# Down projection of an encoder layer: low parts and differences moved from GpSimd to VectorE, products in another order

## The chip, the cores and the metric

One core of one Trainium2 chip runs the whole program. The metric is the device time of one launch in microseconds, median over the runs.

## The reference, cut to what matters

```
h = RMSNorm(x); gu = h @ w_gate_up;  g, up = halves of gu
x = x + (silu(g) * up) @ w_down          # (1024 rows, 2816) @ (2816, 1024), float32
y = RMSNorm(x) * final_norm_g
```

The two request groups of 512 rows each have gone through mixing and cross attention before this. Here only the last product, `(silu(g) * up) @ w_down`, and the final norm matter. Everything is float32.

## The kernel before, in words

**Three products for one.** Every float32 operand is split in a rounded high part (`w_hi`, made by ScalarE with a copy to the rounded type) and a low part, whole minus high (`w_lo`, made by a subtraction). TensorE then multiplies high by high, low by high and high by low into the same PSUM tile (`three`, L1973 to L1977).

**Seven products for eight.** The down projection is computed as a 2x2x2 block product with seven block products, named P1 to P7. The left operand's blocks are activations (1408 by 512, transposed), and their combinations lie in DRAM (`a_mem`). The right operand's four blocks B11, B12, B21, B22 are quarters of `w_down`, kept in SBUF in `wd` (11 tiles of 128x512 each), and their combinations B12-B11, B22-(B12-B11), that minus B11, and B21 minus it are made in place in `wd`. The four output quarters x11, x12, x21, x22 (first digit: request group, second: half of the columns) are sums of products: P1 belongs to all four.

**A chunk.** Each block product is a sum over CHUNKS = 11 steps, so the stage has NW2 = 77 chunks, counted by w; i = w // 11 is the place of the product in `DOWN`, c = w % 11 the step. A chunk needs one activation tile `a_raw` (loaded from `a_mem` into 4 buffers by SyncE's queue, L704) and one weight tile of `wd`, each split in high and low, in a ring of RING = 6 slots: two slots per chunk, so three chunks deep. TensorE does 12 matmuls of 128x512 per chunk, three for each of the four row tiles.

**Who does what, in which order.** Every engine works through its own list:

- ScalarE (`down_hi`, L1305): for chunk w+3, as soon as chunk w has freed its two slots, the two high parts. It also copies P1's four PSUM tiles to `p1_t` (L1356), and does the squares and roots of the final norm (`last_root`, L1344, and L1367).
- GpSimd (`down_lo`, L876): the low part of each `a_raw` tile; besides that the 12 additions of `p1_t` to `x_res` (`add_p1`, L881) and the 11 differences for B21 (L895). After its last low part it multiplies four half rows by the gain (L906).
- VectorE (`down_weight`, L1866): the low part of each weight tile (L1401, a helper's line), three sorts of differences, 33 of them (L1874, L1878, L1882), 28 additions of PSUM tiles to `x_res` (`add_out`, L1922), and `last_norm` (L1912).
- SyncE's queue (L722 to L745): loads `a_raw`, `wd` (44 tiles of 256 KB), and `x_res`, which was spilled to `x_mem` before (`load_x`, 8 tiles of 512 KB), all in one queue. `load_wd` waits for the load eight places earlier in `WD_LOADS` (L714), and `load_a(w)` for the low part of chunk w-4.

**Banks.** Products use PSUM banks 0 to 3 or 4 to 7 (`first` in `down_tile`, L2476). P2, P5 and P4 start with `more`, that is on top of what lies in the bank. Before, P2 comes directly after P1 in banks 0 to 3, P5 directly after P6 there, and P4 directly after P7 in banks 4 to 7. So P2's first matmuls wait for ScalarE's copies of P1, P5's for VectorE's additions of P6 to `x_res`, P4's for those of P7.

**The end.** The last product's last three chunks run row tile by row tile (L2518 to L2525), so that the norm of the first rows starts before the last matmul; for that, chunk 75 has to be ready when chunk 74 starts.

## Time and profile before

| | |
|---|---|
| median of 3 runs | 1398.92 us (1398.33 to 1399.81) |
| the profiled execution | 1400.05 us, its span 1398.3 us |
| PE busy in the span | 1363.7 us (98%) |
| VectorE busy | 841.8 us (60%) |
| ScalarE busy | 672.2 us (48%) |
| GpSimd busy | 826.9 us (59%) |
| TensorE's granted clock, mean | 0.998 of full speed |

The profile's times are counted from the start of the span. A matmul's row has its start and its length; matmuls are pipelined, so the next one starts 0.23 us after, while the row is 0.39 us long. Brackets at the end of a row tell how long the engine was idle before it and who released it.

### The profile page before, as it was taken

How to read it: one execution, taken by the hardware profiler on the slowest of the kernel's cores; microseconds unless marked ns; L12 is line 12 of the kernel's file. 1: busy time of each engine (PE TensorE's matmuls, PEld its weight loads, DVE VectorE, ACT ScalarE, POOL GpSimd, SP SyncE). 2: the span in 40 equal slices, each digit the busy share in tenths (PEclk: the TensorE clock that was granted, in tenths of full speed). 3: DMA queues.
4: the chain of work that ended last, by engine and by line, in shares of the span. 5: the costliest groups of instructions: out<-in, count | busy, mean ns of one | idle time of the engine just before them, and what ended most of it. 6: DMA issues, size and time to landing. Idle time of an engine off the chain costs nothing.

```text
span 1398.3 us, 18103 instructions
## 1 busy us (share of the span) xinstructions
PE 1363.7 (98%) x6560; PEld 1139.0 (81%) x6560; DVE 841.8 (60%) x1036; ACT 672.2 (48%) x1252; POOL 826.9 (59%) x621
## 2 busy tenths in 40 slices
PE   8999999999999999999999999999999999999997
PEld 6977789888898777888887788888888888878776
DVE  3677547143457682641637875566566665498966
ACT  5577646445335873653546433333333233444355
POOL 4657858732445876694156755555555453477885
PEclk9999999999999999999999999999999999999999
DMA  8501154414322104362252142233332327863334
GB/s 282 161 27 35 31 180 144 151 38 136 104 61 83 46 8 143 123 188 83 61 183 89 60 151 98 98 110 109 114 103 93 113 84 242 307 218 113 83 99 158
DMA packets 101032, 164.65 MB, mean 118 GB/s; under 512 B 8784, under 2 KB 42960, under 8 KB 100944
## 3 DMA queue, kind: packets, MB, share of 16 engines
q1 hardware_dynamic: 100944, 163.49, 35.5%
q8 instruction: 53, 0.87, 0.3%
q14 instruction: 35, 0.29, 0.1%
HBM read 134.89 MB, written 28.57 MB: 117 GB/s over the span
## 4 chain that ended last, share of the span: by engine, by line
PE 84%; DVE 6%; POOL 5%; ACT 2%; issue 2%; DMA 1%; ACTq 0%; SPq 0%; DVEq 0%
PE ps L1975 26%; PE ps L1977 26%; PE ps L1976 26%; POOL w_lo L760 2%; PE ps L2132 1%; DMA a_raw<-a_mem 1%; PE ps L2160 1%; PE ps L2164 1%; PE ps L2161 1%; DVE w_lo L1401 1%; ACT junk L935 1%; DVE x_res L1513 1%; PE ps L2348 0%; DVE y_n L1480 0%; POOL h_lo_P L760 0%
## 5 line engine op out<-in xcount | busy, mean ns | idle before, releaser
L760 POOL TENSOR_TENSOR w_lo<-w_raw,w_hi 128x512 fp32r<-128x512 f32 (+2 forms) x236 | 307.5, 1319 | 219.4 <-ACT w_hi L913 218.9
L1975 PE MATMUL ps<-h_hi_P,w_hi 128*128 128x512 f32 x616 | 241.1, 391 | 4.3 <-issue 2.1
L1976 PE MATMUL ps<-h_lo_P,w_hi 128*128 128x512 f32 x616 | 240.4, 390 | 0.0
L1977 PE MATMUL ps<-h_hi_P,w_lo 128*128 128x512 f32 x616 | 240.3, 390 | 0.0
L913 ACT ACTIVATE w_hi<-w_raw 128x512 fp32r<-128x512 f32 (+2 forms) x236 | 140.5, 607 | 191.5 <-PE ps L1977 165.0
L760 POOL TENSOR_TENSOR w_lo<-w_sum,w_hi 128x512 fp32r<-128x512 f32 x88 | 118.5, 1350 | 115.8 <-ACT w_hi L913 115.8
L760 POOL TENSOR_TENSOR w_lo<-a_raw,w_hi 128x512 fp32r<-128x512 f32 x77 | 113.5, 1476 | 74.3 <-ACT w_hi L913 74.2
L1975 PE MATMUL ps<-w_hi,act_hi 128*128 128x512 f32 (+2 forms) x384 | 141.2, 368 | 2.0 <-POOL w_lo L760 1.5
L1975 PEld LDWEIGHTS ps<-h_hi_P,w_hi 128*128 128x128 f32 x616 | 116.0, 188 | 30.5 <-issue 4.1
L1976 PE MATMUL ps<-w_lo,act_hi 128*128 128x512 f32 (+2 forms) x384 | 139.9, 364 | 0.0
L1977 PE MATMUL ps<-w_hi,act_lo 128*128 128x512 f32 (+2 forms) x384 | 139.8, 364 | 0.0
L1977 PEld LDWEIGHTS ps<-h_hi_P,w_lo 128*128 128x128 f32 x616 | 116.1, 188 | 24.3
L1401 DVE TENSOR_TENSOR w_lo<-wd,w_hi 128x512 fp32r<-128x512 f32 x77 | 107.0, 1393 | 47.9 <-ACT w_hi L913 47.7
L1976 PEld LDWEIGHTS ps<-h_lo_P,w_hi 128*128 128x128 f32 x616 | 116.0, 188 | 23.9
L1975 PE MATMUL ps<-w_hi 128*128 128x512 f32 x308 | 121.1, 393 | 5.1 <-DVE w_lo L1401 3.2
L760 POOL TENSOR_TENSOR w_lo<-gu_raw,w_hi 128x512 fp32r<-128x512 f32 x58 | 87.7, 1513 | 63.0 <-ACT w_hi L913 61.9
L1977 PE MATMUL ps<-w_hi,w_lo 128*128 128x512 f32 x308 | 120.0, 390 | 0.0
L1976 PE MATMUL ps<-w_lo,w_hi 128*128 128x512 f32 x308 | 119.9, 389 | 0.0
L913 ACT ACTIVATE w_hi<-w_sum 128x512 fp32r<-128x512 f32 x88 | 54.5, 626 | 120.8 <-PE ps L1977 74.1
L913 ACT ACTIVATE w_hi<-a_raw 128x512 fp32r<-128x512 f32 x77 | 48.6, 632 | 119.3 <-PE ps L1977 110.2
L760 POOL TENSOR_TENSOR pt_lo<-prob,pt_hi 128x512 fp32r<-128x512 f32 x64 | 82.9, 1304 | 27.0 <-ACT pt_hi L913 26.8
L1975 PEld LDWEIGHTS ps<-w_hi,act_hi 128*128 128x128 f32 x384 | 72.1, 188 | 13.4 <-issue 3.3
(255 smaller groups left out, 3004.5 us busy)
## 6 DMA issues: line engine op xcount, KB each, us to landing
gu_raw<-in_w_gate_up SPq DMA_DIRECT2D x22, 1024.0 KB, 5.5
a_raw<-a_mem SPq DMA_DIRECT2D x77, 256.0 KB, 2.7
w_raw<-in_w_xkv SPq DMA_DIRECT2D x64, 256.0 KB, 3.3
a_mem<-down_sum SPq DMA_DIRECT2D x44, 256.0 KB, 2.6
wd<-in_w_down SPq DMA_DIRECT2D x44, 256.0 KB, 6.0
a_mem<-act_t SPq DMA_DIRECT2D x33, 256.0 KB, 2.2
w_raw<-in_w_out SPq DMA_DIRECT2D x32, 256.0 KB, 2.7
w_raw<-in_w_xq SPq DMA_DIRECT2D x32, 256.0 KB, 3.0
```

The costliest lines, as they stand in the source:

```text
L760: return nc.gpsimd.tensor_tensor(out, whole, hi.bitcast(F32), ALU.subtract)
L913: return nc.scalar.activation(out, in_, ACT.Copy)
L935: return nc.scalar.activation(junk, src, ACT.Square, scale=float(width) ** -0.5, accum_out=mean_sq[:, col:col + 1]).then_inc(squares.sem, 1)
L1401: return nc.vector.tensor_tensor(out, whole, hi.bitcast(F32), ALU.subtract)
L1513: nc.vector.tensor_tensor(o, bank(ten), o, ALU.add).then_inc(psum_free.sem, 1)
L1975: nc.tensor.matmul(out, s_hi, m_hi, start=start, stop=False, skip_group_check=more)
L1976: nc.tensor.matmul(out, s_hi, m_lo, start=False, stop=False, skip_group_check=more)
L1977: return nc.tensor.matmul(out, s_lo, m_hi, start=False, stop=stop, skip_group_check=more)
L2132: last = nc.tensor.matmul(ps[:, A_BANK + i, :], qt_hi[0:DQ, h % 2, t * P:(t + 1) * P], kt_hi[0:DQ, h % 2, :], start=True, stop=True)
L2160: nc.tensor.matmul(out, kt_hi[0:DQ, j, o], qt_lo[0:DQ, j, :], start=True, stop=False)
L2161: nc.tensor.matmul(out, kt_lo[0:DQ, j, o], qt_hi[0:DQ, j, :], start=False, stop=False)
L2164: nc.tensor.matmul(out, kt_hi[0:DQ + 1, j, o], qt_hi[0:DQ + 1, j, :], start=False, stop=True).then_inc(b_full.sem, 1)
```

## The change

It takes everything but the first three low parts (FIRST = 3) and the gain products at the end off GpSimd in this stage. VectorE makes the low part of the activation tile and of the weight tile of each chunk, and all four sorts of differences, with start chunks of their own (`B12_FROM` and so on: 17, 27, 38 and 58; before 22, 30, 44 and, on GpSimd, every second chunk from 47). P1 is added to x12, x21 and x22 straight from PSUM while P3 runs in the other four banks; the copy `p1_t` is gone. The order of the products is P1, P3, P2, P6, P7, P5, P4, and the products take banks 0 to 3 and 4 to 7 in turn: between two products in the same banks there is always a whole one in the others. `WD_LOADS` loads B11 and B22 first, then B21 and B12. The second group's `x_res` is reloaded at chunks 15 to 18 and not at 26 to 29. The roots of the first group's norm move from the sixth product to the last (c = 2 to 5), the half squares from c = 1 and 3 to c = 6 and 7, `last_norm` of the first group from c = 0 to 3 to c = 5 to 8.

```diff
-    WD_LOADS = ([(j, c) for j in range(2) for c in range(CHUNKS)]
-                + [(j, c) for c in range(CHUNKS) for j in (2, 3)])
+    WD_LOADS = ([(j, c) for j in (0, 2) for c in range(CHUNKS)]
+                + [(j, c) for c in range(CHUNKS) for j in (1, 3)])
-    DOWN = ("P1", "P2", "P3", "P6", "P5", "P7", "P4")
+    DOWN = ("P1", "P3", "P2", "P6", "P7", "P5", "P4")
+    FIRST = 3
...
                 if w >= 4:
-                    sp.wait_ge(w_ready.sem, w_ready.at(G, NV + w - 4 + 1))
+                    if w - 4 < FIRST:
+                        sp.wait_ge(w_ready.sem, w_ready.at(G, NV + w - 4 + 1))
+                    sp.wait_ge(wd_ready, w - 4 + 1)
...
-                if w == 26:
+                if w == CHUNKS + T:
                     sp.wait_ge(mult_done, 3 * CHUNKS)
-                if 26 <= w < 26 + T:
-                    load_x(1, w - 26)
+                if CHUNKS + T <= w < CHUNKS + 2 * T:
+                    load_x(1, w - CHUNKS - T)
...
-            for w in range(NW2):
+            for w in range(FIRST):
                 down_lo(w)
...
-                if i == 6 and c in (1, 3):
-                    for t in (c - 1, c):
-                        act.wait_ge(x22_done, t + 1)
+                if i == 6 and c in (T + 2, T + 3):
+                    for t in (2 * (c - T - 2), 2 * (c - T - 2) + 1):
+                        act.wait_ge(x22_p5, t + 1)
...
+            B12_FROM, B22_FROM, B11_FROM, B21_FROM = 2 * CHUNKS - 5, 3 * CHUNKS - 6, 4 * CHUNKS - 6, 5 * CHUNKS + 3
...
+                if 0 <= w - B21_FROM < CHUNKS:
+                    k = w - B21_FROM
+                    b11, b21, b22, b12 = parts(k)
+                    dve.wait_ge(b22_diff, k + 1)
+                    nc.vector.tensor_tensor(b21, b21, b22, ALU.subtract).then_inc(b21_diff, 1)
+                if w >= FIRST:
+                    dve.wait_ge(w_hi_done.sem, w_hi_done.at(G, n))
+                    sub(w_lo[:, (n - 1) % RING, :], a_raw[:, w % 4, :], w_hi[:, (n - 1) % RING, :])
                 dve.wait_ge(w_hi_done.sem, w_hi_done.at(G, n + 1))
                 sub(w_lo[:, n % RING, :], wd_tile(i, c), w_hi[:, n % RING, :]).then_inc(wd_ready, 1)
...
+                if i == 1 and 2 <= c < 2 + T:
+                    if c == 2:
+                        dve.wait_ge(x_back[0], 16 * T)
+                    add_out(0, c - 2, BANK, 0, p1_added)
+                if i == 1 and 2 + T <= c < 2 + 2 * T:
+                    if c == 2 + T:
+                        dve.wait_ge(x_back[1], 16 * T)
+                    add_out(0, c - 2, 0, 0, p1_added)
+                    add_out(0, c - 2, BANK, 0, p1_added)
...
-                if i == 6 and c < T:
-                    last_norm(c)
+                if i == 6 and 5 <= c < 5 + T:
+                    last_norm(c - 5)
...
-                first = T if p in ("P3", "P7", "P4") else 0
+                first = T if p in ("P3", "P6", "P5") else 0
                 more = p in ("P2", "P5", "P4")
                 if c == 0:
                     if p == "P2":
-                        pe.wait_ge(p1_out, t + 1)
+                        pe.wait_ge(p1_added, T + 2 * (t + 1))
                     if p == "P6":
-                        pe.wait_ge(x11_done, t + 1)
+                        pe.wait_ge(x12_p3, t + 1)
+                    if p == "P7":
+                        pe.wait_ge(x11_done, t + 1)
```

**SyncE's queue, chunks 14 to 18** (L705 and L704 load an activation tile, L717 and L716 weight tiles, L721 and L720 a tile of `x_res`). Before, the stretch from the last reload of the first group on:

```order
L716 DMA wd<-in_w_down 128x512 x3
L704 DMA a_raw<-a_mem 128x512
L720 DMA x_res<-x_mem 128x1024
L716 DMA wd<-in_w_down 128x512 x3
L704 DMA a_raw<-a_mem 128x512
L716 DMA wd<-in_w_down 128x512 x3
L704 DMA a_raw<-a_mem 128x512
```

Now:

```order
L717 DMA wd<-in_w_down 128x512 x3
L705 DMA a_raw<-a_mem 128x512
L721 DMA x_res<-x_mem 128x1024
L717 DMA wd<-in_w_down 128x512 x3
L705 DMA a_raw<-a_mem 128x512
L721 DMA x_res<-x_mem 128x1024
L717 DMA wd<-in_w_down 128x512 x3
L705 DMA a_raw<-a_mem 128x512
L721 DMA x_res<-x_mem 128x1024
```

The two stretches begin at chunk 14; in the new one the pattern goes on for chunks 17 and 18. Four loads of 512 KB stand between the activation tiles of chunks 15, 16, 17, 18 and 19, where before there were weight tiles alone.

**VectorE, chunks 17 to 19 of its loop** (L1923 is an addition from PSUM, L1859 the difference B12-B11, L1379 a low part):

```order
L1923 TENSOR_TENSOR x_res<-ps,x_res 128x512 x2
L1859 TENSOR_TENSOR wd<-wd 128x512
L1379 TENSOR_TENSOR w_lo<-a_raw,w_hi 128x512
L1379 TENSOR_TENSOR w_lo<-wd,w_hi 128x512
L1923 TENSOR_TENSOR x_res<-ps,x_res 128x512 x2
```

Four chunks in a row have five operations each on VectorE; before, the same stretch had one, the low part of the weight tile.

**VectorE, the last chunks** (L1398 is the product of `last_norm`). Before:

```order
L1401 TENSOR_TENSOR w_lo<-wd,w_hi 128x512
L1914 RECIPROCAL stats<-stats 128x1
L1420 SCALAR_TENSOR_TENSOR x_res<-x_res,stats,y_gain 128x1024
L1401 TENSOR_TENSOR w_lo<-wd,w_hi 128x512 x2
L1957 TENSOR_SCALAR stats<-stats 128x4
L1401 TENSOR_TENSOR w_lo<-wd,w_hi 128x512 x3
```

Now, up to the last low parts of the program:

```order
L1910 RECIPROCAL stats<-stats 128x1
L1398 SCALAR_TENSOR_TENSOR x_res<-x_res,stats,y_gain 128x1024
L1379 TENSOR_TENSOR w_lo<-a_raw,w_hi 128x512
L1379 TENSOR_TENSOR w_lo<-wd,w_hi 128x512
L1910 RECIPROCAL stats<-stats 128x1
L1398 SCALAR_TENSOR_TENSOR x_res<-x_res,stats,y_gain 128x1024
L1379 TENSOR_TENSOR w_lo<-a_raw,w_hi 128x512
L1379 TENSOR_TENSOR w_lo<-wd,w_hi 128x512
```

The products of `last_norm` stand between the low parts of the last three chunks. On GpSimd the four gain products (L906) follow at once on the low part of chunk 2, and wait only for their squares.

## Rows read from the trace of the kernel before

**Rows 1.** Timeline, PE: start us, length us, instruction; first chunk, second, last matmul

```profile
1172.87 0.39 PE L1975 MATMUL ps<-w_hi 128*128 128x512 f32 x1
...
1175.59 0.39 PE L1975 MATMUL ps<-w_hi 128*128 128x512 f32 x1
...
1390.75 0.39 PE L1977 MATMUL ps<-w_hi,w_lo 128*128 128x512 f32 x1
```

**Rows 2.** Timeline, PE: matmuls that started late, and one before such a one

```profile
1179.16 0.47 PE L1975 MATMUL ps<-w_hi 128*128 128x512 f32 x1 [0.69 <-DVE w_lo L1401]
...
1220.49 0.47 PE L1975 MATMUL ps<-w_hi 128*128 128x512 f32 x1 [0.28 <-DVE w_lo L1401]
...
1295.51 0.39 PE L1977 MATMUL ps<-w_hi,w_lo 128*128 128x512 f32 x1
1296.78 0.47 PE L1975 MATMUL ps<-w_hi 128*128 128x512 f32 x1 [0.88 <-DVE x_res L1927]
...
1319.52 0.47 PE L1975 MATMUL ps<-w_hi 128*128 128x512 f32 x1 [0.39 <-DVE w_lo L1401]
...
1360.66 0.47 PE L1975 MATMUL ps<-w_hi 128*128 128x512 f32 x1 [0.66 <-DVE x_res L1927]
...
1382.68 0.47 PE L1975 MATMUL ps<-w_hi 128*128 128x512 f32 x1
```

**Rows 3.** Timeline, VectorE and GpSimd with work waiting on both; last, GpSimd starting alone

```profile
1319.30 1.78 DVE L1882 TENSOR_TENSOR wd<-wd 128x512 f32<-128x512 f32 x1
1321.00 1.78 DVE L1401 TENSOR_TENSOR w_lo<-wd,w_hi 128x512 fp32r<-128x512 f32 x1
...
1320.48 1.75 POOL L760 TENSOR_TENSOR w_lo<-a_raw,w_hi 128x512 fp32r<-128x512 f32 x1
...
1383.41 1.30 POOL L760 TENSOR_TENSOR w_lo<-a_raw,w_hi 128x512 fp32r<-128x512 f32 x1 [1.43 <-ACT w_hi L913]
```

**Rows 4.** Timeline, VectorE with GpSimd idle or the operand in PSUM

```profile
1359.83 2.47 DVE L1927 TENSOR_TENSOR x_res<-ps,x_res 128x512 f32<-128x512 f32 x4
1362.23 0.67 DVE L1401 TENSOR_TENSOR w_lo<-wd,w_hi 128x512 fp32r<-128x512 f32 x1
```

**Rows 5.** Timeline, SyncE's queue: the load of chunk 17's activation tile

```profile
1212.29 0.38 SPq L704 DMA_DIRECT2D a_raw<-a_mem  x1
```

**Rows 6.** Timeline, ScalarE: the first high part of chunks 17, 18, 19, 20

```profile
1217.80 0.63 ACT L913 ACTIVATE w_hi<-a_raw 128x512 fp32r<-128x512 f32 x1 [4.56 <-DMA a_raw<-a_mem]
...
1219.73 0.63 ACT L913 ACTIVATE w_hi<-a_raw 128x512 fp32r<-128x512 f32 x1 [0.78 <-DMA a_raw<-a_mem]
...
1221.68 0.63 ACT L913 ACTIVATE w_hi<-a_raw 128x512 fp32r<-128x512 f32 x1 [0.80 <-DMA a_raw<-a_mem]
...
1224.65 0.63 ACT L913 ACTIVATE w_hi<-a_raw 128x512 fp32r<-128x512 f32 x1 [1.81 <-DMA a_raw<-a_mem]
```

**Rows 7.** Stretches: us, busy of PE, PEld, DVE, ACT, POOL, granted clock, DMA share, GB/s

```profile
1193.00:1199.00 6.00, 6.00 (x29) 4.95 (x28) 2.73 (x2) 2.83 (x5) 2.59 (x2) 1.00 1.00 376
...
1216.00:1222.00 6.00, 5.72 (x26) 4.45 (x25) 2.44 (x2) 2.62 (x5) 2.58 (x2) 1.00 0.89 298
```

**Rows 8.** Timeline, VectorE: the long products of the norm, without and with GpSimd

```profile
1369.42 1.28 DVE L1420 SCALAR_TENSOR_TENSOR x_res<-x_res,stats,y_gain 128x1024 f32<-128x1024 f32 x1
1370.62 1.79 DVE L1401 TENSOR_TENSOR w_lo<-wd,w_hi 128x512 fp32r<-128x512 f32 x1
...
1372.52 2.40 DVE L1420 SCALAR_TENSOR_TENSOR x_res<-x_res,stats,y_gain 128x1024 f32<-128x1024 f32 x1
```

**Rows 9.** Timeline, ScalarE: a chunk's first high part, and the end of a half square

```profile
1363.66 0.64 ACT L913 ACTIVATE w_hi<-a_raw 128x512 fp32r<-128x512 f32 x1 [2.48 <-PE ps L1977]
...
1365.24 0.19 ACT L1367 ACTIVATION_READ_ACCUMULATOR junk<-x_res 128x1 f32 x1
```

**Rows 10.** PE after a pause earlier in the program: timeline, then that stretch's row

```profile
784.94 0.62 PE L1975 MATMUL ps<-h_hi_P,w_hi 128*128 128x512 f32 x1 [1.86 <-issue]
...
785.00:788.50 3.50, 3.50 (x9) 2.72 (x10) 2.33 (x4) 2.21 (x3) 1.54 (x1) 0.51 0.78 266
```

More of the change, by code:

```diff
@@ L731, in _ @@
                 if w < 7 + CHUNKS:
-                    load_wd(1, w - 7)
+                    load_wd(2, w - 7)
                 if 14 <= w < 14 + CHUNKS:
-                    load_wd(2, w - 14)
+                    load_wd(1, w - 14)
                     load_wd(3, w - 14)
@@ L1352, in _ @@
                 i, c = divmod(w, CHUNKS)
-                if c == CHUNKS - 1 and DOWN[i] == "P1":
-                    for t in range(T):
-                        act.wait_ge(tile_full, T * i + t + 1)
-                        copy(p1_t[:, t, :], ps[:, t, :]).then_inc(p1_out, 1)
-                if i == 5 and 6 <= c < 6 + T:
-                    t = c - 6
+                if i == 6 and 2 <= c < 2 + T:
+                    t = c - 2
                     if t == 0:
@@ L1930, in _ @@
                 i, c = divmod(w, CHUNKS)
-                if i == 1 and c == CHUNKS - 1:
-                    dve.wait_ge(x_back[0], 16 * T)
-                if c == CHUNKS - 1 and i in (1, 2, 3, 5):
-                    for t in range(T):
-                        if i == 1:
-                            add_out(i, t, 0, 0, x11_done)
-                        if i == 2:
-                            dve.wait_ge(p1_added, t + 1)
-                            add_out(i, t, BANK, T, x12_p3)
-                        if i == 3:
-                            dve.wait_ge(p1_added, T + t + 1)
-                            add_out(i, T + t, 0, 0, x21_p6)
-                        if i == 5:
-                            dve.wait_ge(x22_p5, t + 1)
-                            add_out(i, T + t, BANK, T, x22_done)
@@ L1946, in _ @@
-                if i == 5 and c < T:
+                if i == 1 and 2 <= c < 2 + T:
[7 more added lines that the diff above has]
+                    add_out(0, c - 2, BANK, 0, p1_added)
+                t = c - 1
@@ new lines, in _ @@
+                if i == 2 and 0 <= t < T:
+                    dve.wait_ge(p1_added, t + 1)
+                    add_out(1, t, BANK, T, x12_p3)
+                if i == 3 and 0 <= t < T:
+                    add_out(2, t, 0, 0, x11_done)
+                if i == 4 and 0 <= t < T:
+                    dve.wait_ge(p1_added, T + 2 * t + 1)
+                    add_out(3, T + t, 0, T, x21_p6)
+                if i == 5 and 0 <= t < T:
+                    dve.wait_ge(p1_added, T + 2 * t + 2)
+                    add_out(4, T + t, BANK, 0, x22_done)
@@ L1955, in _ @@
-                if i == 6 and c == T + 1:
+                if i == 6 and 5 <= c < 5 + T:
+                    last_norm(c - 5)
+                if i == 6 and c == 2 * T + 1:
                     dve.wait_ge(squares.sem, squares.at(G, 3 * T))
@@ L2508, in wait_down @@
             def wait_down(w):
-                pe.wait_ge(w_ready.sem, w_ready.at(G, NV + w + 1))
+                if w < FIRST:
+                    pe.wait_ge(w_ready.sem, w_ready.at(G, NV + w + 1))
                 pe.wait_ge(wd_ready, w + 1)
```

58 lines of the change are left out of this document (22 added, 36 removed).

## The prediction

> **What bounds the kernel now.** I read the page first: TensorE is busy 98% of the span, so only its pauses can be won. Then its timeline in the down stage. A chunk of 12 matmuls takes 1175.59 - 1172.87 = 2.72 us, 0.227 us per matmul; the stage's 924 matmuls begin at 1172.87 and the last at 1390.75 [rows 1]. Without a pause that would be 923 x 0.2267 = 209.3 us; it is 217.9. **8.6 us of pauses** are all that this stage can give back.
>
> Where they are [rows 2]: the pair at 1295.51 and 1296.78 shows how to count. The distance is 1.27 us instead of 0.23, and the first matmul after a pause costs 0.08 more: 1.12 in all, which is the 0.88 in brackets plus 0.24. So counted:
>
> - 1179.16: 0.93, VectorE's low part of chunk 2 is late.
> - 1220.49 to 1244: 2.1, of which 0.52 at 1220.49 (chunk 17); the other three are of the same kind and lie between 1236 and 1244.
> - 1296.78 and 1360.66: 1.12 and 0.90, a product waits for the additions of the one before in its own banks.
> - 1316 to 1333: five, 1319.52 with 0.63 stands for them, 2.8 in all.
> - 1382.68: 0.25. The rest, 0.5, is spread thin.
>
> Why VectorE is late: when GpSimd and VectorE both have work, they take turns [rows 3]. VectorE's starts are 1.70 us apart, with one GpSimd operation between. Alone, a low part is followed 0.60 us later by the next operation and four additions from PSUM take 2.40 (1359.83 to 1362.23) [rows 4]. So one GpSimd operation takes 1.10 us from VectorE.
>
> **The change, part by part.** The sum is made against the profiled execution, 1400.05 us with a span of 1398.3; it lies 1.1 above the median of 1398.92, and I put the difference onto the median.
>
> *Low parts and differences without GpSimd.* VectorE gets 74 low parts, 11 differences and 12 additions more. Its list in the stage is 151 low parts, 44 differences and 40 additions, 235 x 0.60 = 141 us of 218, while GpSimd's turns of 1.10 us go. In a usual chunk VectorE has two to four operations, 1.2 to 2.4 us, below 2.72. The five pauses at 1316 to 1333 lie where both engines had three or four operations per two chunks in turn; now VectorE has four per chunk at most there: 2.8 won. At 1179 the last `down_sum` and the low part behind it no longer share with GpSimd, whose list ends at chunk 2: 1.1 us sooner, 0.93 won.
>
> *Banks in turn.* P2 waits for additions that are made during P3, up to c = 9; P6, P7, P5 and P4 for additions made at c = 1 to 4 of the product before, six chunks ahead: 1.12 + 0.90 won. The 4 ScalarE copies cost nothing before and win nothing. Sum so far: **-5.8**.
>
> *SyncE's gate.* `load_a(w)` now waits for both low parts of chunk w-4. The second ends about 1.16 (two high parts, the second starting 0.54 after the first) + 0.1 + 0.68 after the first high part began, 2.0 us in all; GpSimd's, 1.30 long when it starts alone [rows 3], ended at 0.7 + 1.3 = 2.0. Nothing.
>
> *The four reloads of `x_res` at chunks 15 to 18.* Here the queue is full already. Chunk 17's activation tile is issued only at 1212.29 [rows 5], behind weight tiles whose `load_wd` waits for earlier landings; its high part starts at 1217.80 after 4.56 us of waiting [rows 6]. TensorE was due at 1220.05 (its previous matmul began at 1219.82). Now two loads of 512 KB stand in front of it and push the landings that `load_wd` waits for. The price of one such load has no row of its own; it is bounded by the rates of full stretches, 376 and 298 GB/s [rows 7]: 1.4 and 1.8 us. I take 1.55, between them, as the tile's neighbourhood has both. Chunk 17's first high part: 1217.80 + 3.1 = 1220.9, its low parts 2.0 later, 1222.9: **2.85** late instead of 0.5. (All of SyncE's times and TensorE's move 0.93 earlier together, so I leave the shift out.) Chunks 18, 19 and 20 had high parts 1.93, 1.95 and 2.97 apart [rows 6]; one more reload each before 18 and 19 makes 3.5, 3.5, 2.97, over 2.72 by 0.75 + 0.8 + 0.25 = **1.8**. Then TensorE has no lead, and in VectorE's loop at chunks 17 to 20 there are five operations each, 3.0 us: 4 x 0.28 = **1.1**. Together 5.75, where there was 2.1: **+3.7**. Bounds: nothing at all, if TensorE's lead and the idle time of the queue take the loads up (then even the 2.1 goes), and 0.9 more, at 1.8 us a load.
>
> *The end.* ScalarE's half squares now come at c = 6 and 7, behind chunk 71's end, and GpSimd, idle since chunk 2, does its gain products at once. Count from the end of chunk 71. ScalarE's two high parts, then the square: it is done 1.8 us after the first high part began [rows 9], which begins 0.1 to 0.2 after the chunk's end, so GpSimd starts at 2.0. VectorE has just made the low parts of chunk 74 (2.2) and still needs, for chunks 75 and 76, twice 0.17 + 1.2 + 0.6 + 0.6 (reciprocal, long product: 1369.42 to 1370.62 [rows 8], two low parts): 5.1, without GpSimd done at 7.3. With it, each product waits its turn: the long one took 2.40 instead of 1.28 beside one GpSimd operation [rows 8], 1.12, which agrees with the 1.10. Four products: 4.4, done at 11.7. TensorE needs chunk 76 two chunks and four row tiles after 0, at 5.44 + 2.72 = 8.2. It is **3.5** late, where it was 0.25: **+3.2**. The Trainium skill, page SBUF — State Buffer, section Who interferes with whom, says that whichever of the two starts first keeps the shared port pair for its whole instruction. By that a GpSimd product would cost all of the 1.30 us of a GpSimd operation, and the end 4 x 0.2 = 0.8 more than I take; the rows show 1.10, and the sum goes by them. Lower bound nothing, if the products fall before or after the low parts.
>
> *ScalarE at c = 2 to 5.* It did squares and roots beside the high parts in the sixth product without a pause of TensorE; each fits in a chunk, and the table load with the first is worked off by c = 5. Nothing.
>
> **Sum: -5.8 + 3.7 + 3.2 = +1.1**, 1398.9 + 1.1 = **1400.0**. 0.2% is 2.8 us, about what a measurement can tell from no change.
>
> **Rivals.**
>
> - *The reloads cost nothing* and the low parts come in time at chunk 17. For: 298 GB/s in the later stretch against 376 in the earlier [rows 7] shows that the queue has some room there, which the loads may fill. Against: chunk 17 was late already [rows 2]. -5.8 - 2.1 + 3.2 = -4.7: 1394.2. Chance 0.17.
> - *The gain products cost nothing*, the reloads do: -5.8 + 3.7 - 0.25 = -2.4: 1396.5. Chance 0.12. Both cost nothing: -8.1: 1390.8. Chance 0.09.
> - *Slower: the clock falls in a new pause.* At 784.94 a matmul came after an idle 1.86 us, with shorter pauses just before, and the next 3.5 us ran at a granted 0.51, which is the level of 1.2 GHz; nine matmuls instead of some 15 [rows 10], 1.6 us lost. The pauses in the down stage, up to 0.88 us idle, left it at 2.4 GHz. The new ones would be 2.2 to 3.1 us idle at chunk 17 and some 2.3 at chunk 74. If it falls in both: +1.1 + 3.2, 1403.2. It decides from a pause above that of 784.94 on. The Trainium skill's page TensorE: Matmul & The Clock Gate, section HAM oscillation, tells that waits for transfers bring the clock down time and again; no run here shows that in this stage. Against: TensorE worked without a break for tens of us before each. Chance 0.17, most of it over 0.2%.
> - *Forecast*, 0.45, its own range 1398.5 to 1401.7 from the two bounds of the reload's price and a GpSimd product that takes 0.7 to 1.3 us.
>
> **How the numbers follow.** Faster by over 0.2% (below 1396.1): most of the first rival, both together, a third of the second: 0.29. Slower (above 1401.7): 0.17. Within: 0.54. The range leaves out 1390.8 and the far end of the slower case: 1392.5 to 1403.3.
>
> **What would show it right or wrong.** VectorE's low parts at 0.60 us spacing, no turns of 1.70 before chunk 71; no pause at a product's start and none at 1179; a pause of 2 to 3.5 us at chunk 17, with ScalarE's first high part waiting for `a_raw`, then three or four short ones; GpSimd's four products beside the last `last_norm`s and a pause of about 2.5 us at chunk 74. Wrong: no waits for `a_raw` near chunk 17, gain products after the last low part, or a new wait elsewhere, above all at the start of P2 or P6.

## The result, and the profile after

| | before | changed |
|---|---|---|
| median of 18 runs each | 1398.95 us (1397.89 to 1399.90) | 1401.72 us (1399.75 to 1404.34) |
| profiled execution, its span | 1400.05 us, 1398.3 us | 1401.99 us, 1400.2 us |
| TensorE in the down stage: first matmul, last matmul | 1172.87, 1390.75 | 1173.39, 1392.92 |
| the same, in us, of which pauses | 217.9, 8.6 | 219.5, 10.3 |
| from the last matmul's start to the end of the span | 7.55 us | 7.28 us |

The changed kernel takes 1.0018 times as long, 95% interval 1.0011 to 1.0025: slower by some 2.8 us, in the range and 1.7 us above the forecast of 1400.0.

The page first. Busy time of the engines, and the group of the down stage's first matmuls with what they waited for:

```profile
PE 1364.8 (97%) x6560; PEld 1142.3 (82%) x6560; DVE 834.9 (60%) x1133; ACT 670.1 (48%) x1248; POOL 680.3 (49%) x524
...
L1977 PE MATMUL ps<-w_hi 128*128 128x512 f32 x308 | 121.7, 395 | 6.1 <-DVE w_lo L1379 6.1
```

GpSimd lost 147 us of work, VectorE got 97 instructions more and still went from 841.8 to 834.9 us busy: an operation that waits for its turn is recorded as busy (a low part with 1.78 us beside GpSimd [rows 3], with 0.67 alone [rows 4]), so much of VectorE's work before was waiting. And all that the down stage's matmuls waited for is one thing, VectorE's low part, 6.1 us in all. The trace says that these are three waits. PE's timeline (start us, length us, instruction, idle before and releaser):

```profile
1219.40 0.39 PE L1979 MATMUL ps<-w_hi,w_lo 128*128 128x512 f32 x1
1221.13 0.50 PE L1977 MATMUL ps<-w_hi 128*128 128x512 f32 x1 [1.34 <-DVE w_lo L1379]
...
1223.77 0.39 PE L1979 MATMUL ps<-w_hi,w_lo 128*128 128x512 f32 x1
1226.44 0.50 PE L1977 MATMUL ps<-w_hi 128*128 128x512 f32 x1 [2.29 <-DVE w_lo L1379]
...
1227.38 0.63 PE L1977 MATMUL ps<-w_hi 128*128 128x512 f32 x1
1227.80 0.63 PE L1978 MATMUL ps<-w_lo,w_hi 128*128 128x512 f32 x1
...
1380.40 0.39 PE L1979 MATMUL ps<-w_hi,w_lo 128*128 128x512 f32 x1
1383.24 0.50 PE L1977 MATMUL ps<-w_hi 128*128 128x512 f32 x1 [2.46 <-DVE w_lo L1379]
```

Pauses at chunk 17 (1219.40 to 1221.13, 1.73 for 0.23, and 0.11 with the next matmul: 1.6 us), chunk 18 (2.6 us) and chunk 74 (2.7 us). Behind the second and the third, matmuls start 0.43 us apart instead of 0.23; the stretches say the same in their clock column, the one before the last two (us, busy of PE, PEld, DVE, ACT, POOL, granted clock, DMA share, GB/s). These stretches reach a little over the slow part at both ends:

```profile
1226.50:1230.40 3.90, 3.90 (x11) 3.06 (x12) 3.08 (x6) 1.77 (x4) 0.00 (x0) 0.58 1.05 389
1383.60:1387.60 4.00, 4.00 (x12) 3.16 (x11) 3.96 (x5) 0.00 (x0) 0.72 (x1) 0.57 0.32 131
```

TensorE worked there at the lower of its two levels, 1.2 GHz. Behind chunk 18's wait nine starts took 3.64 us (1227.03 to 1230.67) instead of 9 x 0.227 = 2.04, behind chunk 74's ten took 3.88 instead of 2.27: 1.6 us each time. The sum is 1.6 + 2.6 + 1.6 + 2.7 + 1.6 = 10.1 of the 10.3 us. Nothing else is left of [rows 2]: no pause at 1179, at the start of a product, or at 1316 to 1333.

This sum tells where the time is, not what the low clock costs. VectorE's list from chunk 19's low parts on, and TensorE's first matmul of chunk 23:

```profile
1228.41 0.69 DVE L1379 TENSOR_TENSOR w_lo<-a_raw,w_hi 128x512 fp32r<-128x512 f32 x1 [0.82 <-ACT w_hi L895]
...
1241.03 0.69 DVE L1379 TENSOR_TENSOR w_lo<-wd,w_hi 128x512 fp32r<-128x512 f32 x1
...
1241.78 0.48 PE L1977 MATMUL ps<-w_hi 128*128 128x512 f32 x1
```

From 1228.41 to chunk 23's low parts VectorE is never idle, with five operations and 3.0 us a chunk, and at 1241.78 TensorE is waiting for it again (0.1 us). So TensorE is there when VectorE's list lets it be, and the slow matmuls behind chunk 18 only filled time in which it would have waited: net they cost nothing. Behind chunk 74 it is different; the runs below whose clock stayed up there put the net price at 0.9 us.

Why chunks 17 and 18 are late, from ScalarE's first high parts of chunks 16 to 19 and SyncE's queue:

```profile
1213.64 0.63 ACT L895 ACTIVATE w_hi<-a_raw 128x512 fp32r<-128x512 f32 x1 [3.54 <-DMA a_raw<-a_mem]
...
1219.12 0.63 ACT L895 ACTIVATE w_hi<-a_raw 128x512 fp32r<-128x512 f32 x1 [4.33 <-DMA a_raw<-a_mem]
...
1224.43 0.63 ACT L895 ACTIVATE w_hi<-a_raw 128x512 fp32r<-128x512 f32 x1 [4.16 <-DMA a_raw<-a_mem]
...
1227.75 0.63 ACT L895 ACTIVATE w_hi<-a_raw 128x512 fp32r<-128x512 f32 x1 [2.17 <-DMA a_raw<-a_mem]
```

```profile
1206.97 0.38 SPq L705 DMA_DIRECT2D a_raw<-a_mem  x1
1207.40 0.43 SPq L721 DMA_DIRECT2D x_res<-x_mem  x1
1207.93 7.89 SPq L717 DMA_DIRECT2D wd<-in_w_down  x3
1215.91 0.38 SPq L705 DMA_DIRECT2D a_raw<-a_mem  x1
```

Chunk 17's tile is issued at 1215.91, 3.6 us later than in [rows 5], behind three weight tiles whose issues take 7.89 us, nearly all of it waiting for earlier landings. Meanwhile the queue ran almost dry: 72, 16 and 133 GB/s in the three microseconds from 1214 on. The stretches:

```profile
1204.00:1210.00 6.00, 6.00 (x28) 4.99 (x27) 2.97 (x5) 2.87 (x6) 0.00 (x0) 1.00 1.04 394
1210.00:1216.00 6.00, 6.00 (x28) 4.96 (x27) 3.21 (x6) 1.26 (x3) 0.00 (x0) 1.00 0.71 266
1216.00:1222.00 6.00, 4.66 (x21) 3.54 (x20) 3.01 (x6) 1.15 (x2) 0.00 (x0) 1.00 0.80 286
1222.00:1228.00 6.00, 3.71 (x15) 2.72 (x14) 2.77 (x5) 1.40 (x3) 0.00 (x0) 0.92 1.04 401
```

Between two stretches of 394 and 401 GB/s lie 12 us at 266 and 286, just ahead of the pauses. I had read 298 GB/s in [rows 7] as room for more transfers. It is room that SyncE, held at a wait, cannot use; the kernel before has such waits at the same place, 5.21 and 4.63 us long (from 1201.79 and 1207.57).

At the end, VectorE beside GpSimd's four gain products (`POOL`, the last row):

```profile
1377.68 2.13 DVE L1398 SCALAR_TENSOR_TENSOR x_res<-x_res,stats,y_gain 128x1024 f32<-128x1024 f32 x1
1379.73 1.78 DVE L1379 TENSOR_TENSOR w_lo<-a_raw,w_hi 128x512 fp32r<-128x512 f32 x1
1381.43 1.75 DVE L1379 TENSOR_TENSOR w_lo<-wd,w_hi 128x512 fp32r<-128x512 f32 x1
...
1383.30 2.12 DVE L1398 SCALAR_TENSOR_TENSOR x_res<-x_res,stats,y_gain 128x1024 f32<-128x1024 f32 x1
```

```profile
1377.33 7.00 POOL L888 TENSOR_TENSOR x_res<-x_res,y_gain 128x512 f32<-128x512 f32 x4 [204.03 <-ACT junk L1345]
```

From start to start the long product takes 2.05 instead of 1.20, the two low parts 1.70 and 1.68 instead of 0.60, the second long product 2.03: 0.85 + 1.10 + 1.08 + 0.83 = 3.9 us for four GpSimd operations.

### The profile page after: what moved, and what is told of

The parts are those of the page before. It is cut to its first block, busy times and chain, and to the rows that moved or that the text cites. A ratio compares the mean times of both kernels' runs of the same rounds, so it can differ in the third digit from the quotient of the medians.

```text
span 1400.2 us, 18031 instructions
## 1 busy us (share of the span) xinstructions
PE 1364.8 (97%) x6560; PEld 1142.3 (82%) x6560; DVE 834.9 (60%) x1133; ACT 670.1 (48%) x1248; POOL 680.3 (49%) x524
## 4 chain that ended last, share of the span: by engine, by line
PE 88%; DVE 5%; ACT 3%; POOL 2%; issue 2%; DMA 1%; SPq 0%; ACTq 0%; DVEq 0%
PE ps L1977 27%; PE ps L1979 27%; PE ps L1978 27%; POOL w_lo L761 1%; PE ps L2134 1%; PE ps L2162 1%; ACT junk L917 1%; PE ps L2166 1%; PE ps L2163 1%; DVE x_res L1491 1%; DVE w_lo L1379 1%; PE ps L2350 0%; DVE y_n L1458 0%; POOL h_lo_P L761 0%; ACT w_hi L895 0%
## 5 line engine op out<-in xcount | busy, mean ns | idle before, releaser
L888 POOL TENSOR_TENSOR x_res<-x_res,y_gain 128x512 f32<-128x512 f32 x4 | 7.0, 1779 | 204.0 <-ACT junk L1345 204.0
L1379 DVE TENSOR_TENSOR w_lo<-a_raw,w_hi 128x512 fp32r<-128x512 f32 x74 | 52.3, 706 | 57.6 <-ACT w_hi L895 57.6
```

Source lines behind the costliest of these rows:

```text
L1379: return nc.vector.tensor_tensor(out, whole, hi.bitcast(F32), ALU.subtract)
```

## The experiments

Theory: the reloads in the full queue (chunks 17 and 18) and the gain products beside the last low parts (chunk 74) each bring a pause with a stretch of low clock, and eat what the removal of the turns and the order of the banks win. Rivals: VectorE's own longer list is what is late; the queue's bytes, or its order, or the reloads alone. "Before" in each set of runs is the kernel before on the same chip: 1399.54 in the first set (gain products late, activation tile first, GpSimd's low parts, reloads twice), 1399.20 in the second (reloads at 7 to 10, quarters from 18, gain products on VectorE, both), 1399.06 in the last (list in order, norms early, split). The changed kernel was not run again in these sets, so a difference to its 1401.7 can be off by the 0.1 to 0.6 us that the kernel before moved; the lengths of the stage, each from one trace, are free of that.

**Gain products late.**

```diff
             pool.wait_ge(gain_in, 32)
+            pool.wait_ge(wd_ready, NW2)
             for t in range(T):
```

> The changed kernel, with one wait more: GpSimd's four gain products begin only after the last low part (chunk 76). Theory (turns between GpSimd and VectorE at the end): the pause of 2.84 us before chunk 74 goes (2.7 us with the slow first matmul), and with it the 3.4 us at a granted clock of 0.5 behind it (1.6 us): 1401.7 - 4.3 = 1397.4. The pauses at chunks 17 and 18 stay. Rival (the squares and long norm products are simply too late in the last product, whoever else works): the pause stays within 0.5 us and the time at 1401 or above.

Measured: 1399.33 us (1397.36 to 1401.29, 11 runs), ratio to before 0.9997 (0.9988 to 1.0005). The stage has 215.4 us (1172.98 to 1388.35), 4.1 less, where 4.3 was expected: the pause at chunk 74 and its low clock are gone, and VectorE's own list with four norms keeps up. But behind the last matmul there are now 9.15 us, not 7.28. VectorE there:

```profile
1382.69 2.39 DVE L1399 SCALAR_TENSOR_TENSOR x_res<-x_res,stats,y_gain 128x1024 f32<-128x1024 f32 x1
1385.00 1.25 DVE L1960 TENSOR_SCALAR stats<-stats 128x4 f32<-128x4 f32 x1
1386.16 1.28 DVE L1924 TENSOR_TENSOR x_res<-ps,x_res 128x512 f32<-128x512 f32 x2
```

Two turns now stand in front of the last additions, 1.1 us each (the long product 2.31 from start to start, the small operation 1.16, where they take 1.20 and 0.07 alone). They are the 1.9 us: the second of the last four row tiles was full at about 1384.3, 18 matmuls before the end, and without the turns VectorE would have come to the additions at 1384.0 and not at 1386.16.

**Activation tile ahead of the weight tiles.**

```diff
             for w in range(7, NW2):
+                load_a(w)
                 if w < 7 + CHUNKS:
                     load_wd(2, w - 7)
...
                     load_wd(3, w - 14)
-                load_a(w)
```

> The changed kernel, with SyncE issuing each chunk's activation tile before the weight tiles of the same turn, not after them; the bytes are the same. Theory (the activation tiles of chunks 17 and 18 are late because they are queued behind weight tiles whose issue waits for landings, and behind the reloads of x_res): the pauses of 1.6 and 2.6 us at chunks 17 and 18 go, and the low clock behind them (1.6 us): about -5.8 + up to 1 us for VectorE's five operations at chunks 17 to 20, 1396.5. Rival (VectorE itself is the limit there, by its five operations and its wait for the reloads): the pauses stay, -1 us at most.

Measured: 1399.08 us (1398.05 to 1401.85, 11 runs), ratio 0.9997 (0.9989 to 1.0006). The pauses move one chunk on and shrink to 1.36 and 1.04 us from start to start (1222.17, 1226.18), without low clock; the four small ones of VectorE's five operations stay (1.1 us, 1229.84 to 1239.22). Up to chunk 23 that is 3.4 us of pauses instead of the 6.0 of the change: half of the theory's gain. SyncE's block is still there, it only comes behind the tile of its own chunk:

```profile
1209.49 0.38 SPq L705 DMA_DIRECT2D a_raw<-a_mem  x1
1209.96 6.72 SPq L717 DMA_DIRECT2D wd<-in_w_down  x3
```

**Low parts on GpSimd, the rest as changed.**

```diff
-    FIRST = 3
+    FIRST = NW2
```

> The changed kernel, with all 77 low parts of the activation tiles back on GpSimd (FIRST = 77); order of products, additions and differences stay on VectorE as changed. The gain products then follow GpSimd's last low part, as in the run with the late gain products, so it is to be read against that one. Theory (VectorE loses 1.1 us to each GpSimd operation beside it): VectorE's starts 1.7 us apart where both have work, the pause at chunk 2 (0.9) is back, and chunks 17 to 20 with two additions, a difference and a low part beside one GpSimd operation are 3.5 us each, 3 us together; 3 to 5 us slower than the run with the late gain products. Rival (the gain of the change came from the order of products alone): the two runs are equal within 0.5 us.

Measured: 1403.90 us (1402.42 to 1405.53, 6 runs), ratio 1.0031 (1.0019 to 1.0043), 2.2 us slower than the change, 4.6 than the version with the gain products late, which has the same order at the end. The trace has eight waits of TensorE for low parts, 8.2 us; those at 1176.89, 1235.06 and 1241.34 stand near pauses of before [rows 2], one at 1228.88 has none like it there, and none is at a product's start or at 1316 to 1333. So the starts of products were mended by the banks' order; the pauses at 1316 to 1333 do not come back with GpSimd's low parts alone and needed its differences and additions besides; the low parts' move is worth 4.6 us by itself, 2.6 of it at chunks 74 and 75.

**The reloads twice**, each into spare space besides.

```diff
                     load_x(1, w - CHUNKS - T)
+                    sp.wait_ge(visit_done, NV)
+                    sp.dma_start(spare[:, w - CHUNKS - T, :], x_mem[w - CHUNKS - T]).then_inc(spare_in, 16)
```

> The changed kernel, with each of the four reloads at chunks 15 to 18 followed by one more load of 512 KB to a spare place that nobody reads. Theory (the queue is full and each such load pushes what is behind it by 1.4 to 1.8 us): chunk 17's activation tile comes 2.8 to 3.5 us later still, the pauses at chunks 17 to 19 grow by 5 to 7 us in all, 1407 or so. Rival (the queue has room, the reloads cost nothing): within 1 us of the changed kernel.

Measured: 1408.40 us (1406.04 to 1409.24, 4 runs), 6.7 us above the change; the span grew by 7.0. Waits of TensorE:

```profile
1218.30 0.50 PE L1982 MATMUL ps<-w_hi 128*128 128x512 f32 x1 [0.94 <-DVE w_lo L1384]
1224.97 0.50 PE L1982 MATMUL ps<-w_hi 128*128 128x512 f32 x1 [3.62 <-DVE w_lo L1384]
1232.10 0.50 PE L1982 MATMUL ps<-w_hi 128*128 128x512 f32 x1 [2.81 <-DVE w_lo L1384]
```

6.7 / 4 = 1.7 us for a load of 512 KB, near the 1.55 that I took for bytes that come on top of a full queue. The expectation (1407, pauses 5 to 7 us longer) holds.

**Reloads at chunks 7 to 10.**

```diff
-                if w == CHUNKS + T:
+                if w == 7:
                     sp.wait_ge(mult_done, 3 * CHUNKS)
-                if CHUNKS + T <= w < CHUNKS + 2 * T:
-                    load_x(1, w - CHUNKS - T)
+                if 7 <= w < 7 + T:
+                    load_x(1, w - 7)
```

> The changed kernel with the reloads of the second group's x_res at chunks 7 to 10 of SyncE's list instead of 15 to 18, nothing else. This isolates where those 2 MB stand: the bytes are the same. Theory: at 7 to 10 the queue has only quarter 2's tile beside the activation tile, so the 512 KB a chunk are hidden and the pauses of 1.6 and 2.6 us at chunks 17 and 18 with the low clock go back to what the kernel before had (0.5 us at chunk 17) or less: 1401.7 - 5 = 1396.7. Rival: the queue is a whole chunk behind from chunk 7 on, whatever order the bytes have, and the backlog meets chunk 17 all the same: no gain, 1401; or the pause only moves to chunks 9 to 13: 1400 to 1403.

Measured: 1401.43 us (1399.91 to 1403.59, 11 runs), the same as the change. My theory falls and the rival stands: with the second group's reloads gone from chunks 15 to 18, TensorE waits (in the profiled execution, the slowest of the 11) at 1195.67, 1212.54, 1216.04, 1222.97 and 1227.02, 5.3 us from start to start in all, less 0.23 each. SyncE is blocked as before, with no reload between these loads:

```profile
1207.63 6.23 SPq L717 DMA_DIRECT2D wd<-in_w_down  x3
...
1214.43 4.72 SPq L717 DMA_DIRECT2D wd<-in_w_down  x3
```

It is not the reloads' place that matters but something in the weight loads: their bytes, or the landings they wait for. `load_wd` waits for the landing of the tile eight places before it in the list `WD_LOADS`. From chunk 14 to 17, quarter 2's last four tiles and the first of quarters 1 and 3 are issued mixed, while in the list all of quarter 2 stands first. So `(3, 3)`, place 29, waits for place 21, `(2, 10)`, which was issued two places before it. The list of before mixes quarter 1's last tiles in the same way.

**Weight quarters 1 and 3 from chunk 18**, which takes away the mixing and 2 tiles a chunk. It is a third thing too: the differences for quarter 3 start at chunk 22 and not at 17, as they did in the kernel before, so that chunks 20 and 21 have four operations on VectorE and not five.

```diff
-                if 14 <= w < 14 + CHUNKS:
-                    load_wd(1, w - 14)
-                    load_wd(3, w - 14)
+                if 18 <= w < 18 + CHUNKS:
+                    load_wd(1, w - 18)
+                    load_wd(3, w - 18)
...
-            B12_FROM, B22_FROM, B11_FROM, B21_FROM = 2 * CHUNKS - 5, 3 * CHUNKS - 6, 4 * CHUNKS - 6, 5 * CHUNKS + 3
+            B12_FROM, B22_FROM, B11_FROM, B21_FROM = 2 * CHUNKS, 3 * CHUNKS - 6, 4 * CHUNKS - 6, 5 * CHUNKS + 3
```

> The changed kernel with the loads of the weight quarters 1 and 3 begun at chunk 18 of SyncE's list instead of 14, so that each wait for an earlier landing meets tiles in the order of their issue and 2 to 3 tiles of 256 KB fewer stand before the activation tiles of chunks 15 to 18; VectorE's differences for quarter 3 begin 5 chunks later to match. The four reloads of x_res stay where they are. Theory: what is late at chunks 17 and 18 is the queue's total of bytes and the landing waits in front of the activation tiles, and the reloads count as any other bytes; without the weight loads both pauses (1.6 and 2.6 us) and the low clock behind them (1.6 us) go: 1401.7 - 5.5 = 1396.2. Rival: the reloads by themselves make activation tiles late wherever the weight tiles stand (transfers of 512 KB in front of a tile): pauses over 1 us stay at chunks 17 to 20, 1399.5 or more. A third outcome: the queue is full from chunk 18 to 28 instead and pauses move there, 1400 or more.

Measured: 1395.26 us (1393.92 to 1396.19, 6 runs), ratio to before 0.9970 (0.9959 to 0.9982); 6.5 us below the change. No wait near chunk 17, and ScalarE's high parts come at TensorE's pace of 2.72 us, released by it and not by a DMA. The run does not tell its three parts from each other; the next one does for the order of the list:

```profile
1216.78 0.63 ACT L895 ACTIVATE w_hi<-a_raw 128x512 fp32r<-128x512 f32 x1 [1.57 <-PE ps L1979]
...
1219.50 0.63 ACT L895 ACTIVATE w_hi<-a_raw 128x512 fp32r<-128x512 f32 x1 [1.56 <-PE ps L1979]
```

**The list in the order of issue**, nothing else: same bytes, same places.

```diff
+    WD_LOADS = WD_LOADS[:CHUNKS + 7] + [p for c in range(CHUNKS) for p in
+                                        ([(2, 7 + c)] if c < 4 else []) + [(1, c), (3, c)]]
```

> The changed kernel with the list of weight loads in the order in which SyncE issues them, so that each waits for the landing of the eighth load before it in the queue; in the change, the tiles of quarters 1 and 3 stand behind all of quarter 2's in the list but between them in the queue, and one of them waits for a tile issued only just before. The same loads at the same places, no byte more or less. It tells bytes from waits. Theory now (bytes): chunks 15 to 18 put up to 1.5 MB a chunk into a queue that moves 350 to 376 GB/s, 4.0 to 4.3 us for a chunk of 2.72 us; the order of the waits cannot mend it: pauses of 2.5 to 4.5 us in all stay at chunks 16 to 20, 1399.5 to 1401.7. Rival (waits): SyncE's wait of 7.9 us at the three weight loads before chunk 17's activation tile is what holds it back; with it gone the tile is issued 3 to 5 us earlier and the pauses and the low clock behind them go: 1401.7 - 5.5 = 1396.2 or less.

Measured: 1398.64 us (1397.27 to 1399.10, 11 runs), ratio 0.9993 (0.9985 to 1.0002), 3.1 us below the change; between the two numbers that I had given. The longest issue of weight tiles near chunk 17 is now 2.98 us, and chunk 17's pause 1.2. SyncE, the stretches, and VectorE's first low part of chunk 19:

```profile
1203.81 2.98 SPq L719 DMA_DIRECT2D wd<-in_w_down  x3
...
1213.60 2.52 SPq L719 DMA_DIRECT2D wd<-in_w_down  x2
```

```profile
1210.00:1216.00 6.00, 6.00 (x28) 4.83 (x27) 3.38 (x6) 2.14 (x4) 0.00 (x0) 1.00 1.05 396
1216.00:1222.00 6.00, 5.02 (x22) 3.83 (x22) 3.69 (x7) 2.01 (x4) 0.00 (x0) 1.00 1.04 393
```

```profile
1225.14 0.69 DVE L1381 TENSOR_TENSOR w_lo<-a_raw,w_hi 128x512 fp32r<-128x512 f32 x1 [0.84 <-ACT w_hi L897]
```

The queue is full right through, 396 and 393 GB/s where it had 266 and 286. What stays are pauses at chunks 17, 18 and 19 (2.5 us together), whose high parts wait for `a_raw` behind a full queue: the bytes. Four small ones follow, at chunks 20 to 23, with starts 3.00 us apart (1229.49 to 1238.49), 1.1 us together. These are not the queue's: ScalarE's high parts are there in time, and VectorE has no idle time from 1225.14 on. They are its five operations a chunk. Up to chunk 23 the stage has 3.7 us of pauses where the change had 6.0, so the list's order is worth 2.3 us at this place. Waits and bytes each hold a part, which neither of my two theories had.

Seven traces tell what the clock does here. Count from the stage's first matmul to VectorE's start on chunk 19's low parts, and take all the pauses up to chunk 23:

| | VectorE's start | pauses | low clock there |
|---|---|---|---|
| changed kernel | 55.02 | 5.96 | yes |
| gain products late | 55.21 | 6.16 | yes |
| activation tile first | 52.48 | 3.41 | no |
| reloads twice | 62.07 | 12.99 | yes |
| reloads at 7 to 10 | 54.80 | 5.72 | no |
| list in order | 52.74 | 3.67 | no |
| gain products on VectorE | 55.47 | 6.41 | yes |

In every row the pauses are VectorE's start less 49.1 us, with the low clock and without. In all but one, that start is set by ScalarE's high part of chunk 19, which waited for its tile; with the reloads at 7 to 10 VectorE's list is without idle time from chunk 18 on. The landing of the tile and VectorE's list behind it decide, and the low clock in front of them costs nothing more.

At the end the clock stayed up behind the pause of 2.8 us, here and in the run with the quarters from chunk 18. There a second wait shows, which the slow matmuls of the change had covered. The first is from the run with the quarters from chunk 18, the second from this one:

```profile
1380.38 0.50 PE L1977 MATMUL ps<-w_hi 128*128 128x512 f32 x1 [0.41 <-DVE w_lo L1379]
...
1383.38 0.50 PE L1979 MATMUL ps<-w_hi 128*128 128x512 f32 x1 [0.37 <-DVE w_lo L1381]
```

It is chunk 76's low part. Both traces have 3.4 us of pauses from chunk 74 on, 2.7 and 0.7, the change has 4.4 with the slow matmuls: the low clock costs 0.9 us net there. That is the rest of the 3.2 us by which the stage is shorter (219.5 to 216.3). No run puts the list in order in the kernel before, which has the same mixing; what that alone would give stays open.

**Gain products on VectorE**, behind its last norm of the first group; GpSimd's loop over them is taken out.

```diff
                     nc.vector.tensor_scalar(half_sq[:], half_sq[:], EPS, None, ALU.add).then_inc(half_eps, 1)
+                    for t in range(T):
+                        o = x_res[:, T + t, BANK:D]
+                        nc.vector.tensor_tensor(o, o, y_gain[:, BANK:D], ALU.mult).then_inc(x22_gained, 1)
```

> The changed kernel with the four gain products moved from GpSimd to VectorE, behind its last norm of the first group in the last product's chunk 9; GpSimd then has nothing after chunk 2. Theory: the pause at chunk 74 and the low clock behind it come from GpSimd's turns alone, and the 1.9 us that the late gain products cost behind the last matmul come from the same turns. Then stage and tail both win: down stage 215.4 us as with the late products (4.1 less than 219.5), 7.3 us behind the last matmul, four products of 0.6 us each in idle time of VectorE: 1401.7 - 4.3 = 1397.4. Rival: VectorE's own list is what is late at chunk 74 (four norms of 1.2 us beside two low parts a chunk), GpSimd only adds to it: then a pause of 1 us or more stays at chunk 74, and the four products in VectorE's list delay the last additions: 1399 or more.

Measured: 1398.83 us (1397.40 to 1400.48, 11 runs), ratio 0.9998 (0.9989 to 1.0006). The stage has 215.6 us as expected, but 9.03 us stay behind the last matmul. So the half of the theory that has the four products in idle time of VectorE falls: it has none there. They take 2.41 us (1384.78 to 1387.19) right in front of the last additions, as much as the two turns of GpSimd took there in the run with the products late (2.2 us). Two causes of the same size stand at the same place, and either makes VectorE some 2 us late.

**Both**: gain products on VectorE, quarters 1 and 3 from chunk 18.

> Both of the two edits before together: gain products on VectorE, weight quarters 1 and 3 from chunk 18. Theory: the two causes are independent, the gains add up: 1401.7 - 4.3 - 5.5 = 1391.9, down stage near 210 us, no stretch of low clock in it; faster than both kernels. Rival: with one pause gone the lead of TensorE is used up elsewhere (VectorE's list at chunks 17 to 28 or at 74), then 1394 to 1397.

Measured: 1393.92 us (1393.65 to 1394.08, 5 runs), ratio 0.9961 (0.9949 to 0.9974). The stage goes from 1174.00 to 1383.21, 209.2 us: not one pause is left. It is 2.0 us above the expectation, 1.7 of it since 8.99 us follow the last matmul and not 7.3. VectorE at the end:

```profile
1368.34 0.69 DVE L1374 TENSOR_TENSOR w_lo<-a_raw,w_hi 128x512 fp32r<-128x512 f32 x1 [1.11 <-ACT w_hi L890]
...
1378.75 0.16 DVE L1954 TENSOR_SCALAR stats<-stats 128x4 f32<-128x4 f32 x1
1378.82 2.49 DVE L1957 TENSOR_TENSOR x_res<-x_res,y_gain 128x512 f32<-128x512 f32 x4
1381.23 1.28 DVE L1918 TENSOR_TENSOR x_res<-ps,x_res 128x512 f32<-128x512 f32 x2
```

From 1368.34 to the first of the last additions it has no idle time, and it reaches them at 1381.23, though the second of the last four row tiles had its last matmul 18 matmuls before the end, at 1379.1. While TensorE paused at chunk 74, this backlog was hidden behind it.

**The norms one chunk earlier**, and then **two gain products behind the first two last additions**.

```diff
-                if i == 6 and 5 <= c < 5 + T:
-                    last_norm(c - 5)
+                if i == 6 and 4 <= c < 4 + T:
+                    last_norm(c - 4)
```

> The version with both edits (gain products on VectorE, quarters 1 and 3 from chunk 18), and VectorE's four norms of the first group one chunk earlier, at the last product's chunks 4 to 7 instead of 5 to 8. Theory: what makes the time behind the last matmul 9.0 us instead of 7.3 there is VectorE's own list, which is done with norms, low parts and gain products only at 1381.22 while the first two of the last row tiles were full some 2 us before; the list has 1.1 us idle in front of chunk 5's low parts, so that all behind it moves 1.1 to 1.3 us forward: 1392.7. Rival: the tail is set by ScalarE or the stores and not by VectorE's backlog: 1393.9, no change; or norms at chunk 4 delay a low part: a pause in TensorE at chunks 71 to 73, 1394.5 or more.

```diff
                 add_out(6, T + t, 0, 0, x21_done)
+                if t == 1:
+                    for k in range(2, T):
+                        o = x_res[:, T + k, BANK:D]
+                        nc.vector.tensor_tensor(o, o, y_gain[:, BANK:D], ALU.mult).then_inc(x22_gained, 1)
```

> As the version with the norms a chunk earlier, and two of the four gain products behind the first two of the last additions, where VectorE waits for ScalarE's roots. Theory: VectorE reaches the first of the last additions another 1.2 us earlier, and the two products fill the 0.5 us it waits for the first root and room before the third row tile is full: tail back at 7.3 us, 1392.1. Rival: the two products are then in front of the first norm of the second group and the chain of additions and norms behind it is as late as before: same as the version with the norms early.

Measured: 1391.82 us (1391.60 to 1392.24, 5 runs), ratio to before 0.9948 (0.9936 to 0.9961), and 1391.57 us (1390.56 to 1393.02, 5 runs), ratio 0.9949 (0.9936 to 0.9963). The stage stays without a pause in both (209.3 us), the rest behind the last matmul is 7.8 and 7.4 us. So VectorE's backlog was the cause of the longer end: the shift gives 1.2 us of it back. The rest of the 2.1 us between the medians is ahead of the stage, which starts at 1172.99 here and at 1174.00 in the profiled execution of the version before. The split adds nothing that the times can tell. With the norms early:

```profile
1379.06 1.28 DVE L1918 TENSOR_TENSOR x_res<-ps,x_res 128x512 f32<-128x512 f32 x2
```

So the change's idea, with three small edits to the places around it, is worth 7.2 us (0.5%) where by itself it cost 2.8.

## Why the prediction was right, and where it was not

- **The pauses to be won, -5.8.** Right in every item: 1179, both product starts and the five at 1316 to 1333 are gone, and the thin 0.5 us besides. The run with GpSimd's low parts tells them apart: the first comes back, the products' starts stay clean, and so do 1316 to 1333, where I had named the turns as a whole.
- **The queue at chunks 17 to 20, +3.7.** I put the pauses at 5.75 us; up to chunk 23 they are 6.0, slow matmuls included. The size is right, and that is luck in its parts: chunk 17 was 1.6 us late, not 2.85, chunk 18 2.6, not 0.75, and the two errors meet at chunk 19, whose first high part I had at 1227.9 and which came at 1227.75. VectorE's five operations a chunk are there as I had them; in the change most of their time is hidden under the slow matmuls, in the run with the list in order they are the 1.1 us that I took. The mechanism was half right. I had `load_wd`'s waits in the text, but the price goes by the reloads' bytes alone. What the runs show is that SyncE stood for 7.89 us at a wait that the list's order makes, and the queue ran almost dry: 2.3 us by the run with the list in order. Bytes in a full queue are 2.5 us of what is left there. The reloads' own place is worth nothing: moved to chunks 7 to 10 they cost as much. Their bytes are not nothing, as the doubled ones tell (1.7 us each).
- **The 2.1 us set against it.** Of these only 0.5 are the queue's. The other 1.6, from 1236 to 1244 in the kernel before, come while VectorE and GpSimd take turns, and ScalarE's high parts there are released by TensorE, not by a DMA:

```profile
1238.63 1.77 DVE L1401 TENSOR_TENSOR w_lo<-wd,w_hi 128x512 fp32r<-128x512 f32 x1
...
1240.02 0.63 ACT L913 ACTIVATE w_hi<-a_raw 128x512 fp32r<-128x512 f32 x1 [1.77 <-PE ps L1977]
```

  So the turns' removal was worth 1.6 us more than the 5.8, and the queue cost that much more. The sum stays.
- **The gain products at the end, +3.2.** Right in place, mechanism and size. 3.9 us of turns instead of 4.4: the low parts lost the 1.10 I took, the long products 0.85 and 0.83. I had TensorE 3.5 us late for chunk 76's low part; where the clock stayed up it is 3.4 in all. What I left out is that TensorE stops for chunk 75's first, already at chunk 74's start, and there 2.7 of them stand as one pause.
- **The clock.** It fell in both places of the slower rival, with 1.6 us of slow matmuls each as it was given. But the rival put these on top of the pauses, and they are not: nothing net behind chunk 18, 0.9 behind chunk 74. In the sum the pauses were 5.75 + 3.5 and 0.5 spread thin, 9.75 us; measured are 6.0 + 3.4, nothing thin, and 0.9 for the clock, 10.3. A chance of 0.17 for the fall was too low: the row of before showed one after 1.86 us idle [rows 10], and I expected pauses of over 2.2. The Trainium skill's page TensorE: Matmul & The Clock Gate, section HAM oscillation, tells of waits for transfers that bring the clock down time and again; the fall behind chunk 18's wait for `a_raw` (0.58 granted) agrees with it, and the one behind chunk 74 (0.57) comes after a wait that is no transfer's.
- **The number.** 1401.7 is 1.7 above 1400.0, at the very end of the forecast's own range (1398.5 to 1401.7). 0.5 is the stage; 0.5 more is its later start, from a longer stretch of low clock behind the pause of [rows 10] (matmuls 0.43 us apart from 784.81 to 789.93 here, from 784.94 to 788.34 before), far ahead of the part that was changed, less 0.3 behind the last matmul. The rest, 1.0, lies between the executions: before's profiled one was 1.1 above its median and after's 0.3 above.
- **SyncE's gate and ScalarE's new places**, nothing: no wait of theirs shows.
- **The Trainium skill's page SBUF — State Buffer**, section Who interferes with whom: by its rule of the whole instruction I had a gain product at 1.30 us or more. Here four cost 3.9, 0.97 each, and this does not speak against the rule. The two long products began 0.35 us (1377.33 to 1377.68) and about 0.2 us after a gain product, so that they waited for its rest only, 0.85 and 0.83. The low parts waited 1.10 and 1.08. A GpSimd operation is 1.30 long as a row, but 1.25 from start to start where VectorE leaves it alone (1236.84 to 1238.09 in the kernel before); so a turn costs nearly a whole one, some 0.15 less.

Open: why the low clock comes behind some pauses of 2.8 us and not behind others, and what the list in order would give in the kernel before.

## To carry to other kernels

Where a queue shows less than its full rate just ahead of a wait for it, look at what its issuer waits for before counting bytes: a ring of semaphores indexed by a list is only as good as the list's agreement with the order of issue. Work taken off one engine and put beside another's tight stretch costs by its turns; the same products on the engine that would have been made to wait cost 0.60 us each and no pause of TensorE, but they need room in its list. A pause that goes uncovers the next list in line: here the last additions, 1.7 us, of which one chunk's shift of the norms gave back 1.2. And slow matmuls behind a pause are a cost only where nothing else would have made TensorE wait: see what it waits for next before adding them up.

## What was not expected of the hardware

- An operation of VectorE on 128x4 values took 1.25 us beside a gain product of GpSimd (1385.00 above) where it takes 0.16 alone (1378.75 above).
- The clock fell behind pauses of 2.67 and 2.84 us (chunks 18 and 74 of the change) and of 2.56, 2.83, 2.83, 2.83 and 2.88 us from start to start (gain products late, activation tile first, reloads twice and at 7 to 10, all at chunk 74 but the first, and gain products on VectorE, at chunk 17), and not behind 2.84, 2.83 and 2.89 (quarters from chunk 18, list in order, GpSimd's low parts). The first of the last three, timeline and stretch:

```profile
1376.95 0.50 PE L1977 MATMUL ps<-w_hi 128*128 128x512 f32 x1 [2.44 <-DVE w_lo L1379]
...
1376.80:1380.40 3.60, 3.04 (x13) 2.20 (x13) 3.56 (x6) 0.00 (x0) 1.24 (x1) 1.00 0.13 51
```

  The spread of the runs may go with it: 4.6 us for the change (18 runs), 0.4, 0.6 and 2.5 us for the three versions without a pause in the stage (5 runs each). That one causes the other is not shown.
- VectorE's busy time fell by 7 us though it got 97 instructions more, since waiting for a turn counts as busy.
